# Head groups in the order window, memory, grid; projection pieces placed between the last grid units; grid bias kept unmirrored

## The edit

The groups of units run in the order A, M, B; the chunks follow (ka, va, qa 0 before the first unit, seven chunks instead of six, qm after qa 3), and eleven chunks instead of twelve are spread between the pairs. The tables of the window bias (TA) are made before the first unit. A is normalised at p 18 to 20 and M at p 26 to 28 (before: M at 10 to 13, A at 25 to 27). Two pieces of the output projection that stood behind the last pair move between pairs 30 and 31. The grid bias stays in reversed order of queries: the matmuls BB go, VectorE adds the mask in place, and instead the drains of qb and of oB read PSUM with negative steps.

```diff
-    c = [("mk", 0), ("mk", 1), ("mv", 0), ("mv", 1), ("qm", 0), ("qm", 1)]
-    c += [("qa", 0), ("ka", 0), ("va", 0), ("qa", 1), ("qa", 2), ("qa", 3)]
+    c = [("mk", 0), ("mk", 1), ("mv", 0), ("mv", 1), ("ka", 0), ("va", 0), ("qa", 0)]
+    c += [("qa", 1), ("qa", 2), ("qa", 3), ("qm", 0), ("qm", 1)]
...
-GROUPS = [("M", 0), ("M", 1), ("A", 0), ("A", 1), ("A", 2), ("A", 3), ("B", 0), ("B", 1)]
+GROUPS = [("A", 0), ("A", 1), ("A", 2), ("A", 3), ("M", 0), ("M", 1), ("B", 0), ("B", 1)]
...
+EARLY_WO = {29: ((0, 0),), 30: ((0, 1), (1, 0)), 31: ((0, 2), (1, 1))}
...
-        for c in range(6):
+        for c in range(FIRST):
             for q in range(4):
                 piece(s, c, q)
+            if s == 0 and c >= FIRST - 4:
+                for h in range(2 * (c - FIRST + 4), 2 * (c - FIRST + 5)):
+                    ev.append(("TA", s, (h % 2) * 4 + h // 2))
...
-                if nxt < 48 and nxt < (p + 1) * 12 // 7:
-                    piece(s, 6 + nxt // 4, nxt % 4)
+                if nxt < 44 and nxt < (p + 1) * 11 // 7:
+                    piece(s, FIRST + nxt // 4, nxt % 4)
                     nxt += 1
-            if s == 0 and 3 <= p < 6:
-                t_unit("BB", s, 2 * p - 6)
-                t_unit("BB", s, 2 * p - 5)
-            if s == 0 and p in (6, 7):
-                for h in range(4 * p - 24, 4 * p - 20):
-                    ev.append(("TA", s, (h % 2) * 4 + h // 2))
+            if s == 0 and 7 <= p < 11:
+                for i in range(3 * p - 21, 3 * p - 18):
+                    ev.append(("BB", s, i))
...
+            for kind, at in (("A", 18), ("M", 26)):
+                if p in (at, at + 1):
+                    for n in (2 * (p - at), 2 * (p - at) + 1):
+                        ev.append(("ST", s, kind, n))
+                if p == at + 1:
+                    ev.append(("N", s, kind))
+                if p == at + 2:
+                    ev.append(("NM", s, kind))
...
-            if p in (29, 30, 31):
-                wo(s, 0, 0, (p - 29,))
+            for pi, t in EARLY_WO.get(p, ()):
+                wo(s, 0, pi, (t,))
...
         wo(s, 0, 0, (3,), True)
-        wo(s, 0, 1, (0, 1))
+        wo(s, 0, 1, (2,))
...
-        wo(s, 0, 1, (2, 3), True)
+        wo(s, 0, 1, (3,), True)
         wo(s, 0, 2, (0, 1))
...
+        def backwards(src):
+
+            return src[:, 0:2, :].rearrange("p k (r c) -> p k r c", r=ROWS)[:, :, ::-1, ::-1]
...
-                            dst, src = [by_block(dst[0])], by_row(src)
+                            dst, src = [by_block(dst[0])], by_row(src)[:, ::-1, :, ::-1]
...
-                    nc.tensor.matmul(Tb[u % 2][:, :], anti[:, :], biasB_rows[:, i * 512:(i + 1) * 512],
-                                     start=True, stop=True).then_inc(t_ready[u % 2], 1)
```

More of the change, by code:

```diff
@@ L82 @@
 NGR = len(GROUPS)
-NEEDS = [CHUNKS.index(c) for c in (("qm", 0), ("qm", 1), ("ka", 0), ("qa", 1), ("qa", 2), ("qa", 3), ("kb", 0), ("kb", 1))]
+NEEDS = [CHUNKS.index(c) for c in (("qa", 0), ("qa", 1), ("qa", 2), ("qa", 3), ("qm", 0), ("qm", 1), ("kb", 0), ("kb", 1))]
+FIRST = NEEDS[0] + 1
+MAXED = [sum(k == "M" for k, _, _ in UNIT_LIST[:i + 1]) for i in range(NU)]
+BIASED = [i + 1 - MAXED[i] for i in range(NU)]
 WIDTH = {"M": M_W, "A": A_Q, "B": B_W}
 OCOL = {"A": 0, "B": A_Q, "M": A_Q + B_W}
-KINDS = "MAB"
+KINDS = "AMB"
 WO_ORDER = ((2, 3, 0, 1), (0, 1, 2, 3))
+EARLY_WO = {29: ((0, 0),), 30: ((0, 1), (1, 0)), 31: ((0, 2), (1, 1))}
 X_TILES = (((0,), (1, 2), (3,)), ((1,), (2,), (3,)))
@@ L317, in build_kernel @@
         biasB = cut(mixing, 3072, 12, 256)
-        biasB_rows = mixing[:, 0:3072]
         wraw = mixing[:, 6144:8192].rearrange("p (a b c) -> p a b c", a=2, b=KD)
@@ L332, in build_kernel @@
         ident = sb("ident", [P, P])
-        anti = sb("anti", [P, P])
+        riota = sb("riota", [P, P])
         ones_b = sb("ones_b", [P, P], BF16)
@@ L361, in build_kernel @@
         wts = sb("wts", [P, 2, TT])
-        riota = anti
         tokf = sb("tokf", [P, TT])
@@ L423, in build_kernel @@
         small_loaded = sem("small_loaded")
+        sink_loaded = sem("sink_loaded")
         ln_loaded = sem("ln_loaded")
@@ L680, in routing @@
             dve.wait_ge(sig_done, 2)
-            dve.wait_ge(setup_pool, 9)
+            dve.wait_ge(setup_pool, 8)
             link(nc.vector.tensor_tensor(sel, sc[:, :, :], rbb[:, :].unsqueeze(1).to_broadcast([P, TT, NE]), ALU.add))
@@ L885, in _ @@
             link(nc.gpsimd.memset(ident[:, :], 0.0))
-            link(nc.gpsimd.memset(anti[:, :], 0.0))
             link(nc.gpsimd.memset(izero[:, :], 0))
@@ L890, in _ @@
                                     pattern=[[-1, P]], channel_multiplier=1).then_inc(setup_pool, 1)
-            nc.gpsimd.affine_select(out=anti[:, :], in_=anti[:, :], compare_op=ALU.not_equal, fill=1.0, base=-(P - 1),
-                                    pattern=[[1, P]], channel_multiplier=1).then_inc(setup_pool, 1)
             nc.gpsimd.memset(ones_b[:, :], 1.0).then_inc(setup_pool, 1)
-            pool.wait_ge(setup_pool, 3)
+            pool.wait_ge(setup_pool, 2)
             nc.gpsimd.affine_select(out=tri_b[:, :], in_=ones_b[:, :], compare_op=ALU.is_gt, fill=0.0, base=0,
@@ L906, in _ @@
                            allow_small_or_imprecise_dtypes=True).then_inc(setup_pool, 1)
+            pool.dma_start(sinkb[:, :], sink.partition_broadcast(P)).then_inc(sink_loaded, 16)
             pool.wait_ge(setup_dve, 1)
@@ L920, in _ @@
             for rr in range(ROWS):
-                pool.dma_start(biasB_rows[rr * 16:(rr + 1) * 16, :].rearrange("p (n c) -> p n c", c=256),
+                pool.dma_start(biasB[rr * 16:(rr + 1) * 16, :, :],
                                biasb_dram[:, :, rr:rr + ROWS, :].rearrange("n i a b -> i n (a b)"))\
@@ L928, in _ @@
             pool.dma_start(gcol[:, :], grp_g).then_inc(small_loaded, 16)
-            pool.dma_start(sinkb[:, :], sink.partition_broadcast(P)).then_inc(small_loaded, 16)
             pool.dma_start(rbb[:, :], router_bias.partition_broadcast(P)).then_inc(small_loaded, 16)
@@ L1076, in hi_chunk @@
                 if kind == "wo":
-                    act.wait_ge(small_loaded, 96)
+                    act.wait_ge(small_loaded, 80)
                     dst, src = by_pair(wch[0][:, slot]), by_pair(wraw[:, slot])
@@ L1101, in exp_unit @@
                 if kind == "M":
-                    act.wait_ge(maxed, s * 16 + i + 1)
+                    act.wait_ge(maxed, s * MAXED[-1] + MAXED[i])
                     if a >= 2:
@@ L1109, in exp_unit @@
                     w = key_range(tile)[1] if kind == "A" else 256
-                    act.wait_ge(biased, s * 48 + i - 16 + 1)
+                    act.wait_ge(biased, s * BIASED[-1] + BIASED[i])
                     nc.scalar.activation(pr[:, 0:w], pr[:, 0:w], ACT.Exp, scale=-1.0,
@@ L1124, in _ @@
                     if what == "oB":
-                        ins = nc.scalar.activation(grid_view(xT[0], t), src[:, 0:2, :].rearrange("p k (r c) -> p k r c", r=ROWS),
+                        ins = nc.scalar.activation(grid_view(xT[0], t), backwards(src),
                                                    ACT.Copy)
@@ L1354, in attention_masks @@
             def attention_masks():
-                dve.wait_ge(setup_pool, 8)
+                dve.wait_ge(setup_pool, 7)
                 link(nc.vector.scalar_tensor_tensor(dist, dist, -1.0, dist, ALU.mult, ALU.max))
@@ L1360, in attention_masks @@
                 link(nc.vector.tensor_scalar(scol[:, 1:2], scol[:, 0:1], 15, None, ALU.bitwise_and))
-                link(nc.vector.tensor_copy(nv[:, 0:1], scol[:, 1:2]))
+                link(nc.vector.tensor_scalar(nv[:, 0:1], scol[:, 1:2], -1.0, 15.0, ALU.mult, ALU.add))
                 d = o_sb[:, 0, 96:128]
@@ L1395, in bias_unit @@
                 else:
-                    u2 = T_OF_UNIT[a - 2]
-                    dve.wait_ge(t_ready[u2 % 2], u2 // 2 + 1)
+                    if a >= 2:
+                        u2 = T_OF_UNIT[a - 2]
+                        dve.wait_ge(t_ready[u2 % 2], u2 // 2 + 1)
                     if kind == "A":
@@ L1410, in bias_unit @@
                     if kind == "A" and j == GU - 1:
-                        dve.wait_ge(biased, s * 48 + i - 16 + 1)
+                        dve.wait_ge(biased, s * BIASED[-1] + BIASED[i])
                         g = h // 2
@@ L1425, in _ @@
                     if what == "oB":
-                        ins = nc.vector.tensor_tensor(grid_view(xT[1], t), src[:, 0:2, :].rearrange("p k (r c) -> p k r c", r=ROWS),
+                        ins = nc.vector.tensor_tensor(grid_view(xT[1], t), backwards(src),
                                                       grid_view(xT[0], t).bitcast(F32), ALU.subtract)
@@ L1437, in _ @@
                 elif what == "BB":
[L1438 to L1446, removed]
+                    i = ev[2]
+                    dve.wait_ge(biasb_loaded, 16 * ROWS)
```

(18 more changed lines are left out.)

## The program it belongs to

```
proj = x @ w_in                      # split into qa, ka, va, qb, kb, vb, qm
mk, mv = split(mem @ w_mem_kv)       # 256 memory tokens
oa = window_attention(qa, ka, va, sink)     # A: 8 heads, |t-s| <= 128, ALiBi, sink
ob = neighborhood_attention(qb, kb, vb, rpb)  # B (grid): 4 heads, 8 x 16 window on an 8 x 64 grid, learned bias
om = memory_attention(qm, mk, mv)           # M: 4 heads
mixed = concat(group_rms(oa), group_rms(ob), group_rms(om))
x = layer_norm(ALPHA * x + mixed @ w_out)
x = layer_norm(ALPHA * x + grouped_moe(x))  # 16 experts, top 2 of one group of four
```

## The kernel as it stood

| | before |
|---|---|
| time, median of 3 | 1008.17 us (1004.71 to 1012.0) |
| the profiled execution's own span | 1005.1 us |
| TensorE busy (matmul) | 919.4 us, 91% |
| VectorE busy | 616.7 us, 61% |
| ScalarE busy | 534.2 us, 53% |
| chain of waits, share of TensorE | 41% |
| chain of waits, share of VectorE | 15% |

### Profiler output for the unedited kernel

How to read it: one execution, slowest core, us unless ns; L and a number is a source line. 1 busy time by engine, 2 the same in 40 slices (tenths; PEclk the granted TensorE clock), 3 DMA queues, 4 the chain that set the end, 5 groups by cost and what they waited for, 6 DMA issues and landing times.

```text
span 1005.1 us, 15974 instructions
## 1 busy us (share of the span) xinstructions
PE 919.4 (91%) x4959; PEld 744.9 (74%) x4960; DVE 616.7 (61%) x1182; ACT 534.2 (53%) x1008; POOL 177.8 (18%) x260
## 2 busy tenths in 40 slices
PE   5899999899989999989973999999999999999982
PEld 5777888687877788867742788888888888888850
DVE  5443644655744573465698989989456494564684
ACT  4343565542445565554343878877446584464460
POOL 4300002001000011100011234435222232221301
PEclk9998999989999999989975999999999999999996
DMA  8740114116342352310755999999868697674524
GB/s 252 120 108 22 42 43 130 61 43 201 115 104 84 112 183 54 116 42 22 281 215 171 352 362 394 389 374 392 275 203 260 197 342 228 218 248 116 150 107 193
DMA packets 95119, 183.95 MB, mean 183 GB/s; under 512 B 24064, under 2 KB 52975, under 8 KB 95072
## 3 DMA queue, kind: packets, MB, share of 16 engines
q1 hardware_dynamic: 80496, 137.91, 38.3%
q0 software_dynamic: 14144, 43.88, 16.4%
q10 hardware_dynamic: 432, 1.57, 0.4%
HBM read 159.85 MB, written 28.70 MB: 188 GB/s over the span
## 4 chain that ended last, share of the span: by engine, by line
PE 41%; DVE 15%; issue 6%; DMA 4%; ACT 3%; DVEq 1%; SPq 0%; ACTq 0%; POOL 0%; POOLq 0%
PE O L2009 9%; PE C L1728 7%; PE C L1730 7%; PE C L1729 7%; DVE split_main L1594 6%; PE O L1909 3%; PE T L1962 2%; PE S L1763 2%; PE T L1884 2%; PE S L1969 1%; PE T L1792 1%; DMA mixing<-in_w_out 1%; DMA mixing<-acc_dram 1%; ACT split_main L1092 1%; DVE mixing L1675 1%
## 5 line engine op out<-in xcount | busy, mean ns | idle before, releaser
L1594 DVE TENSOR_TENSOR split_main<-mixing,split_main 128x1024 fp32r<-128x1024 f32 x188 | 217.7, 1221 | 35.0 <-ACT split_main L1092 32.3
L1092 ACT CAST split_main<-mixing 128x1024 fp32r<-128x1024 f32 x188 | 186.4, 1050 | 17.2 <-PE C L1730 7.1
L1728 PE MATMUL C<-split_main,split_aux 128*128 128x512 f32 x368 | 143.9, 391 | 1.3 <-DVE split_aux L1600 1.3
L1730 PE MATMUL C<-split_main,split_aux 128*128 128x512 f32 x368 | 143.9, 391 | 0.0
L1729 PE MATMUL C<-split_main,split_aux 128*128 128x512 f32 x368 | 143.6, 390 | 0.0
L1728 PE MATMUL C<-split_main 128*128 128x512 f32 (+1 forms) x320 | 130.4, 407 | 3.5 <-DVE split_main L1434 3.0
L2009 PE MATMUL O<-split_main,split_aux 128*128 128x512 f32 x552 | 132.7, 396 | 0.0
L1729 PE MATMUL C<-split_main 128*128 128x512 f32 (+1 forms) x320 | 121.6, 380 | 0.0
L1730 PE MATMUL C<-split_main 128*128 128x512 f32 (+1 forms) x320 | 121.4, 379 | 0.0
L2009 PEld LDWEIGHTS O<-split_main,split_aux 128*128 128x128 f32 x552 | 100.2, 188 | 23.4 <-DVE split_aux L1615 4.7
L1728 PEld LDWEIGHTS C<-split_main,split_aux 128*128 128x128 f32 x368 | 69.5, 189 | 15.9 <-issue 1.5
(11 more groups left out here) (341 smaller groups left out, 1435.3 us busy)
## 6 DMA issues: line engine op xcount, KB each, us to landing
mixing<-in_w_down SPq DMA_DIRECT2D x64, 512.0 KB, 8.2
mixing<-in_w_gate SPq DMA_DIRECT2D x64, 512.0 KB, 9.1
mixing<-in_w_up SPq DMA_DIRECT2D x64, 512.0 KB, 6.1
mixing<-in_w_in SPq DMA_DIRECT2D x20, 512.0 KB, 3.8
mixing<-in_w_out SPq DMA_DIRECT2D x16, 512.0 KB, 4.1
mixing<-in_w_mem_kv SPq DMA_DIRECT2D x8, 512.0 KB, 6.1
mixing<-in_w_in SPq DMA_DIRECT2D x16, 256.0 KB, 3.7
x_dram<-x_nat POOLq DMA_DIRECT2D x8, 512.0 KB, 2.9
```

Of the source, the lines that this page charges most:

```text
L1092: nc.scalar.copy(wu[0][:, w, :], raw[:, w, :]).then_inc(unit_hi, 1)
L1594: nc.vector.tensor_tensor(wu[1][:, w, :], raw[:, w, :], wu[0][:, w, :].bitcast(F32), ALU.subtract).then_inc(unit_lo, 1)
L1728: ins = nc.tensor.matmul(out_ap, st[0], mvg[0], start=first, stop=False)
L1730: ins = nc.tensor.matmul(out_ap, st[1], mvg[0], start=False, stop=last)
```

## Measured

The changed kernel is slower by about 0.7%.

The account below looks back on a forecast made before the run. Up to the experts TensorE was taken to bound the kernel, busy nearly without a gap. The terms summed as 1008 - 6 - 8 + 5 + 2 = 1001 us, range 990 to 1010.

Parts of the forecast that it names:

- Bias matmuls: Matmuls that turn the grid bias, taken from TensorE: 12 records, 7.1 us summed, counted as 6 us won because records overlap.
- The end of the grid units: Around pair 28: idle time and lost clock of 16 us behind A's normalisation, half of it, 8 us, counted as won.
- The slower case: M's normalisation repeats A's hole at pair 28, start holes slow the clock, only bias matmuls are won: about 1014 us.
- The first scores: At the first unit: scores need the just finished chunk qa 0; a 2.8 us hole in both sequences, 5 us lost.
- Pieces that leave the tail: Tail of the grid units: two moved projection pieces no longer cover the normalisation of the grid's output, 2 us lost.

## Afterwards

### Why the prediction was wrong

The forecast was 1001 us, with a range of 990 to 1010, and the median came out at 1016.67, slower by 0.66% (interval 0.46 to 0.85%). The main cause is two holes in TensorE's work that the new order of events makes: 7.73 us at the end of the grid units in each sequence, and 9.50 us at the first unit of the first. With both taken away, by normalising M one pair of units earlier and by starting the gather of the grid bias after nine chunks instead of six, the kernel took 998.67 us, 0.9894 of the kernel before. The larger is the one at the end of the grid units: M's normalisation one pair earlier, alone, brought the kernel to 1001.98 us (0.9908). The bias matmuls left out alone, in the old order, gave 0.9916, so the new order with its holes away is not shown to win anything beyond them.

- **Bias matmuls, counted as a gain of 6 us: right.** Alone on the kernel before, the unmirrored bias gave 0.9916 (0.9880 to 0.9953), about 8.5 us, 4.6 us of it seen ahead of the experts. Reversed reads of PSUM were as quick as straight ones, 282 against 281 ns.
- **The end of the grid units, counted as a gain of 8 us: wrong, and the step that failed.** It said that the normalisation of M, narrower than A's, "comes in its place" and that half of the old waits and lost clock is won back. It does not come in that place: A's statistics, root and scaling stood at pairs 25 to 27 and M's stand at 26 to 28. That one pair decides. After pair 27 no projection piece is left, so M's statistics and root held the bias of pair 28 on VectorE until 194.65 us, 5.1 us behind its scores, M's scaling held the drain of A's transposes on ScalarE, and TensorE stood still for 7.73 us in each sequence, where the old waits had been 0.86 and 2.49. The slower case that the prediction named, about 1014 us, had M's normalisation at pair 28 making "the same hole as A's did"; it made more than twice that. Done one pair earlier, it left waits of 1.63 and 0.63 us in each sequence.
- **The first scores, counted as a loss of 2.8 us in each sequence: the wait itself was smaller, and another one beside it was missed.** The scores waited 1.48 us for the drain of qa 0 in the first sequence and 1.61 us in the second. But a seventh chunk ahead of the first unit also puts the split of the ninth chunk ahead of that unit's bias and exponential, and in the first sequence this chunk's load took 16.7 us under the gather. TensorE waited 9.50 us, and its clock was at 0.50 to 0.61 from 55 to 70 us. The slower case had named the slow clock at the start, but in both sequences; it came in the first alone. The kernel before had the gather at the same time and a load of 15.5 us for its ninth chunk, but split that chunk only at 57.9 us, three pairs into the units. With the gather started after ten chunks instead of six, nothing else changed, the wait was 1.41 us and the kernel took 1009.27 us (0.9999).
- **Pieces that leave the tail, counted as a loss of 2 us: the right mechanism, but too small.** They no longer cover the normalisation of the grid's output, which holds the low part of the next weight chunk on VectorE. TensorE waits 3.0 us for that chunk in each sequence, against 0.26 and 0.28 us before, so 5.5 us more in all. These waits stayed, 6.0 us in all, in the kernel with both holes away.

What stays open: ahead of the experts the profiled execution lost 3.3 us, and the ratio of the times says 6.7 (4.7 to 8.6). The one trace had 11.7 us more in the experts, whose code is unchanged, and no other kernel here showed that, so whether the remaining 3 us lie there was not settled.

### What to carry to other kernels

When work moves in a list that several engines walk in order, count for each engine what now stands ahead of the next thing that the bound engine needs, and how much filler is still left at that point: the same normalisation left waits of 1.63 and 0.63 us where pieces still stood around it, and 7.73 us a pair later. A load that came in time behind other work may come too late when the work that needs it moves ahead: the ninth chunk took 15.5 and 16.7 us to load under the gather in both kernels, and only the second had it in front of the first unit. When a wait is moved away, look at once for what was queued behind it; here, with the gather later, a store behind it became the next hole, of 4.61 us.

### What the runs showed of the hardware

A load of 512 KB in two DMAs, 3.7 us each at the median, took 16.7 us while GpSimd's gather was under way. From 45 to 50 us the DMA engines were busy at a share of 1.05 and moved only 121 GB/s; they moved up to 393 GB/s in the experts' part. The two were issued by different engines on different queues. The Trainium skill (DMA: Bandwidth & Descriptors, section "Issuing engines are not separate DMA queues") says that DMAs of all issuing engines run on the same 16 DMA engines and interleave. The trace agrees that a queue of its own did not help the load, but it shows the two interleaved only at the edges: from 38 to 42 us and from 50 to 54 us both queues moved packets, while from 42 to 50 us the load's queue, with the load issued at 41.8 us, moved none. The gather's queue moved 0.96 MB in that time, in 315 packets of about 3 KB. The small packets are the load's own, about 250 bytes each (1132 packets, 0.28 MB, from 56 to 58 us). Why its queue stood still is not shown.

A hole can cost more than its length: behind the 9.50 us TensorE went on at 1.2 GHz (0.52 granted from 65 to 70 us, fully busy), and with a hole of 1.42 us in its place, with M's normalisation one pair earlier and the gather after nine chunks, the clock was 1.00 from 45 to 70 us. The length of the hole does not settle it alone: with the gather after ten chunks and the same move of M the hole was 1.42 us as well, and the clock was 0.66 from 55 to 60 us.
